# Products of 192 columns: from three fp32r terms to one plain fp32 matmul, and GpSimd without remainders

## What was changed

- `is_split(u)` names the units that are still split: part 0 of each head, and gate-up and down. They alone use the ring, in their own numbering (NTH), and hi_until and lo_until walk over them alone.
- Part 1 of each head, the output projection, the embedding, the embedding gate of layer 0 and the key-value projection become one plain fp32 matmul per product on the unit as landed. The first two of these read x_res (192 columns) and heads_mid; the gate reads xg and the key-value projection xk, both in fp32 without a second part. Their waits are `landed(u)` in place of `lo_done(u)`, and head 0's part 1 waits for res_landed too.
- With them go the remainders and rounded copies of the head outputs, of the embedding's input and of the gate's and key-value projection's inputs, and the bank sum at the gate (low_columns, ga_sum).
- GpSimd makes no remainder; VectorE makes them all. A weight unit that is not split frees its home only when PE has used it.
- w_left has 8 places in place of 6, those beyond the gate's data from U_GA0 on. The turned ring places are free from the end of down on, where before they came free during the gate and the key-value projection.

```diff
-def pool_splits(u):
-    return u % 4 == 3 or u in (U_GA0 + 5, U_KV + 1, U_KV + 2)
+def is_split(u):
+    return u % 4 < 2 if u < U_WO else U_GU0 <= u < U_GA0
+SPLIT = [u for u in range(UNITS) if is_split(u)]
+NTH = {u: i for i, u in enumerate(SPLIT)}
...
         def lo_done(u):
-            by_pool = sum(pool_splits(v) for v in range(u + 1))
-            return (lo_pool, by_pool) if pool_splits(u) else (lo_dve, u + 1 - by_pool)
+            return lo_ready, NTH[u] + 1
...
-                elif v is not None and v < U_PLAIN:
+                elif v is not None and is_split(v):
                     sp.wait_ge(*lo_done(v))
...
             def lo_until(u):
-                while next_unit[0] <= min(u, U_PLAIN - 1):
-                    v = next_unit[0]
-                    if not pool_splits(v):
-                        dve.wait_ge(hi_ready, v + 1)
+                while next_unit[0] < len(SPLIT) and SPLIT[next_unit[0]] <= u:
+                    v = SPLIT[next_unit[0]]
...
             add_down(2)
             add_down(3)
-            low(1, 2)
             squares(1, 2)
-            low(1, 3)
             squares(1, 3)
-            gain_low(2)
-            lo_until(U_GA0 + 6)
             norm(1)
             keep(1)
-            lo_until(U_KV)
...
+                    if h == 0 and part:
+                        pe.wait_ge(res_landed, 16)
                     for k in range(NT):
...
-                            pe.wait_ge(*lo_done(u))
+                            pe.wait_ge(*(landed(u) if part else lo_done(u)))
...
+                            if part:
+                                ins = pe.matmul(bank[:, 2 + m, 0:MAIN], raw_unit(u)[:, at_], x_res[:, k, :],
+                                                start=k == 0, stop=k == NT - 1)
...
-            ws_group(G_GA, U_GA0, NT, xm, lambda k: (xlo_r, 2 * NT + k + 1), ((y_r, 6),), 1)
-            ws_group(G_GA + 1, U_GA0 + 4, NT, xm, None, ((mean_r, 4), (var_r, 3)))
+            ws_plain(G_GA, U_GA0, NT, xg, lambda k: (xhi_r, 2 * NT + k + 1), ((y_r, 6),), 1)
+            ws_plain(G_GA + 1, U_GA0 + 4, NT, xg, None, ((mean_r, 4), (var_r, 3)))
```

More of the change, by code:

```diff
@@ L201, in trunk @@
         x_hi, x_lo = (cut(NT * S).rearrange("p (k s) -> p k s", k=NT) for _ in range(2))
-        cut = carver(parts, xk_start)
-        xk = cut(NT * 2 * XW).rearrange("p (k two s) -> p k two s", two=2, s=XW)
         x_raw = scratch[:, 0:NT * S].rearrange("p (k s) -> p k s", k=NT)
@@ L635, in high @@
                     c = C_G + NT * n + k
-                    act.activation(stream(n)[:, k, 0, 0:MAIN], x_res[:, k, :], ACT.Identity, scale=vec[:, c:c + 1]
+                    act.activation(high_part(n, k)[:, 0:MAIN], x_res[:, k, :], ACT.Identity, scale=vec[:, c:c + 1]
                                    ).then_inc(xhi_r, 1)
@@ L1056, in _ @@
             add_heads(1)
[L1057 removed]
+            low(0)
             add_heads(2)
             add_heads(3)
[L1060 removed]
+            low(1)
             squares(0, 1)
[L1062 removed]
+            low(2)
             squares(0, 2)
[L1064 removed]
+            low(3)
             squares(0, 3)
[L1066 removed]
             norm(0)
@@ L1115, in _ @@
             add_down(1)
-            low(1, 0)
-            low(1, 1)
             squares(1, 1)
@@ L1372, in _ @@
                 for part in range(2):
-                    cols = slice(0, S) if part == 0 else slice(M0, S)
                     if h:
@@ L1424, in ws_part @@
                         at_ = slice((k % 2) * 512 + m * P, (k % 2) * 512 + (m + 1) * P)
-                        width = x.shape[3]
-                        ins = product(bank[:, BANK[g] + m, column * width:(column + 1) * width], hi_part(u)[:, at_],
-                                      lo_part(u)[:, at_], x[:, k, 0, :], x[:, k, 1, :],
-                                      k == 0 and column == 0, k == kt - 1 and column == last)
+                        width = x.shape[2]
+                        ins = pe.matmul(bank[:, BANK[g] + m, column * width:(column + 1) * width],
+                                        raw_unit(u)[:, at_], x[:, k, :],
+                                        start=k == 0 and column == 0, stop=k == kt - 1 and column == last)
                 if ks[-1] % 2:
@@ L1486, in _ @@
                         to = bank[:, UP_BANKS[i][m // 2], m % 2 * MAIN:(m % 2 + 1) * MAIN]
-                        ins = product(to, hi_part(u)[:, at_], lo_part(u)[:, at_], pe0[:, k, 0, :], pe0[:, k, 1, :],
-                                      k == 0 and m % 2 == 0, k == PT - 1 and m % 2 == 1)
+                        ins = pe.matmul(to, raw_unit(u)[:, at_], p0_raw[:, k, :],
+                                        start=k == 0 and m % 2 == 0, stop=k == PT - 1 and m % 2 == 1)
                 ins.then_inc(unit_used, 1)
```

192 lines of the change are left out of this document (63 added, 129 removed).

## What the kernel has to compute

```
def reference(x, p, ...):
    for i in range(DEPTH):                      # DEPTH = 2
        if i < N_A:
            h = hgrn2_mixer(x, a_w_in[i], ...)   # proj = x @ w_in -> q, f, v, g; recurrence; rms norm; @ w_out
        else:
            k, v = shared_kv(x, kv_w, kv_b)      # x @ kv_w
            h = swa_sink_mixer(x, k, v, ...)
        x = layer_norm(ALPHA * x + h, ...)
        x = layer_norm(ALPHA * x + (silu(gate) * up) @ w_down, ...)          # gate, up = x @ w_gate_up, hidden 2816
        x = layer_norm(ALPHA * x + sigmoid(x @ w_gate + b_gate) * (p_i @ w_up), ...)
    return x
```

## Where the time went without the edit

| what | us |
|---|---|
| median of 3 runs | 635.89 |
| lowest, highest | 629.67, 638.63 |
| the profiled execution's own time | 628.3 |
| span of its slowest core (core 6) | 626.2 |
| spans of all cores | 619.1 to 626.2 |
| busy in that span: PE, DVE, ACT, POOL | 567.8, 414.6, 270.2, 162.0 |

### Its profile

The page is one execution under the profiler, slowest core; times in us unless marked ns, Lnnn a source line. Parts: engine busy times, 40 slices in busy tenths (PEclk is TensorE's granted clock), DMA queues, the critical chain, the costliest instruction groups (busy, mean ns, idle before and its releaser), DMA issues.

```text
span 626.2 us, 9482 instructions; the slowest of 8 cores (619.1 to 626.2 us)
## 1 busy us (share of the span) xinstructions
PE 567.8 (91%) x3598; PEld 474.9 (76%) x3598; DVE 414.6 (66%) x729; ACT 270.2 (43%) x453; POOL 162.0 (26%) x154
## 2 busy tenths in 40 slices
PE   6979999999999998699999999978579899999995
PEld 5868878889888998599989899978565666444363
DVE  3657687787786869999999998879982502000023
ACT  4606336245254356364746575533533305122144
POOL 0663033033032124653132232446440000000000
PEclk8989999999999998989999999999669769999998
DMA  8994242241241354357666579555259928999940
GB/s 241 317 324 133 65 136 69 67 135 56 81 135 38 99 179 124 135 177 227 203 201 217 186 239 299 167 170 168 68 153 313 334 109 286 315 343 340 315 181 17
DMA packets 32909, 115.26 MB, mean 184 GB/s; under 512 B 3552, under 2 KB 5216, under 8 KB 32864
## 3 DMA queue, kind: packets, MB, share of 16 engines
q1 hardware_dynamic: 32864, 114.66, 57.1%
HBM read 114.38 MB, written 0.26 MB: 183 GB/s over the span
## 4 chain that ended last, share of the span: by engine, by line
PE 55%; DVE 31%; ACT 5%; issue 4%; SPq 3%; DMA 2%; DVEq 0%; ACTq 0%
PE bank L1526 13%; DVE scratch L1079 7%; PE bank L1304 6%; PE bank L1303 6%; PE bank L1302 6%; DVE w_lo L820 6%; PE bank L1410 5%; PE bank L1332 4%; PE bank L1539 3%; DVE scratch L926 2%; DVE parts L969 2%; PE bank L1412 2%; PE bank L1309 2%; DMA w_raw<-weights 2%; DVE scratch L1083 2%
## 5 line engine op out<-in xcount | busy, mean ns | idle before, releaser
L1410 PE MATMUL bank<-parts,w_hi 128*128 128x388 f32 (+1 forms) x592 | 177.7, 371 | 14.8 <-DVE w_lo L820 12.1
L1412 PE MATMUL bank<-parts,w_lo 128*128 128x194 f32 (+1 forms) x592 | 150.8, 255 | 0.0
L1302 PE MATMUL bank<-parts,w_hi 128*128 128x192 f32 (+2 forms) x352 | 123.8, 352 | 15.1 <-DVE parts L969 10.1
L547 ACT ACTIVATE w_hi<-w_raw 128x1024 fp32r<-128x1024 f32 x120 | 121.1, 1049 | 14.9 <-PE bank L1412 9.1
L1410 PEld LDWEIGHTS bank<-parts,w_hi 128*128 128x128 f32 x592 | 114.1, 193 | 17.4 <-issue 15.4
L436 POOL TENSOR_TENSOR w_lo<-w_raw,w_hi 128x1024 fp32r<-128x1024 f32 x33 | 86.3, 2616 | 148.6 <-ACT w_hi L547 148.6
L820 DVE TENSOR_TENSOR w_lo<-w_raw,w_hi 128x1024 fp32r<-128x1024 f32 x87 | 116.0, 1355 | 8.2 <-ACT w_hi L547 7.9
L1412 PEld LDWEIGHTS bank<-parts,w_lo 128*128 128x128 f32 x592 | 115.8, 196 | 0.0
L1304 PE MATMUL bank<-parts,w_lo 128*128 128x192 f32 (+2 forms) x352 | 115.5, 328 | 0.0
L1303 PE MATMUL bank<-parts,w_hi 128*128 128x192 f32 (+2 forms) x352 | 115.3, 328 | 0.0
L1302 PEld LDWEIGHTS bank<-parts,w_hi 128*128 128x128 f32 x352 | 70.6, 201 | 19.0 <-issue 10.0
(11 more groups left out here) (209 smaller groups left out, 798.8 us busy)
## 6 DMA issues: line engine op xcount, KB each, us to landing
w_raw<-weights SPq DMA_DIRECT2D x164, 512.0 KB, 6.2
w_turns<-weights SPq DMA_DIRECT2D x30, 512.0 KB, 18.0
w_left<-weights SPq DMA_DIRECT2D x18, 512.0 KB, 14.7
scratch<-x_cols SPq DMA_DIRECT2D x4, 512.0 KB, 10.4
x_res<-x_cols SPq DMA_DIRECT2D x1, 768.0 KB, 21.4
out_cols<-scratch SPq DMA_DIRECT2D x2, 128.0 KB, 1.8
p_raw<-p_cols SPq DMA_DIRECT2D x1, 192.0 KB, 20.8
vec<-vec_cols SPq DMA_DIRECT2D x1, 83.0 KB, 11.8
```

Source lines behind the costliest of these rows:

```text
L547: act.activation(hi_part(v), raw_unit(v), ACT.Copy).then_inc(hi_ready, 1)
L1302: pe.matmul(to, hi_w, hi, start=start, stop=False)
L1410: pe.matmul(bank[:, BANK[g] + m, 0:2 * width], hi_part(u)[:, at_], both, start=k == 0, stop=False)
L1412: ins = pe.matmul(bank[:, BANK[g] + m, 0:width], lo_part(u)[:, at_], x[:, k, 0, :], start=False, stop=k == kt - 1)
```

## Expected

VectorE was taken to bound gate-up and the gate's surroundings, with heads nearly TensorE-bound. 628.3 + 3.5 - 5 - 1 - 12.5 - 18.5 = 594.8 us, scaled to 602 and given as 600, range 586 to 619.

## On the chip

Faster: a run takes 7.3% less time than it did.

| | before | after | |
|---|---|---|---|
| median, us | 637.26 (4 runs, 629.67 to 642.18) | 598.66 (4 runs, 588.45 to 664.49) | ratio 0.9275, 95% interval 0.9163 to 0.9387 |
| profiled run, its span, us | 628.3, 626.2 (core 6) | 590.08, 588.4 (core 1) | -37.8 in the span |
| once more beside the experiments, us | 628.3 (7 runs) | 588.92 (4 runs) | ratio 0.937, 0.9351 to 0.9388 |

In some executions of most kernels two or more cores ran at a lower granted clock (607.24 and 664.49 are such runs); ratios leave these executions out, and traces are read on cores without it. That the median lies 1.3 us from the 600 forecast is luck: in the terms of the profiled run the forecast was 594.8 and 590.08 came, and 600/635.89 = 0.944 is just above both intervals. The gain was larger than the sum.

The account below looks back on a forecast made before the run.

Parts of the forecast that it names:

- What bounds it: Kernel before: heads nearly TensorE-bound, gate-up groups and the surroundings of layer 0's embedding gate VectorE-bound; chain 31% VectorE, 55% TensorE.
- Plain product, 0.33 us: A 192-column plain fp32 product takes TensorE 0.33 us, as three terms do; the gate's 64 cost 0.05 more each.
- slower rival: Weight loads of plain products in long rows stand outside the streaming: 0.44 us each cancels the gain, 0.55 gives 662; chance 0.04.
- Start, +3.5: Head 0's part 1 waits for x_res until 30.9 us, then runs partly at low clock: 3.5 us lost, bounds +2.5 and +6.
- Heads, -5: Heads 2 to 7: L926 no longer held by GpSimd's remainder, 0.8 us gained in each of six; bounds -3 and -7.
- W_O, norm, gate-up and down, -13.5: Output projection and hand-over -1 us; first norm, gate-up and down -12.5, with the gate-up period falling from 10.09 to 9.28.
- VectorE without gaps: Sign expected in the changed kernel's profile: gate-up period 9.3 us with VectorE still showing no idle time.
- Gate and keys, -18.5: Layer 0's gate and key-value projection: six terms give -19.0, TensorE 0.5 against; third norm 32 us after down, not 51.
- no gap over 2 us: Sign expected in the profile: TensorE has no gap over 2 us between down and the key-value projection.
- DMA, 0: Weight transfers for the second layer have idle time to spare, so the earlier need for weights costs 0 us.
- GpSimd as rival: GpSimd's keep and sums still hold up VectorE, shrinking gains at both norms by 5 and 6 us: 606, scaled 613; chance 0.14.
- The scaling: The 594.8 us sum was multiplied by 635.89/628.3, median of three runs over the profiled run, giving 602.

Follow-up runs that it names:

- experiment 5: Also called a_xres_early: changed kernel with the x_res transfer issued ahead of head 1's weights; ratio to before 0.931 (0.9284 to 0.9336).
- b_dve_all: Kernel before with all remainders made by VectorE, none by GpSimd, products still three-term; no ratio, spans 600.8 to 604.4 us against 618.6 to 628.2 for before.
- Experiment 3: Kernel before with only layer 0's gate and the keys and values in plain fp32; ratio to before 0.966 (0.9638 to 0.9682).
- experiment 6: Changed kernel with 14 places for weights loaded ahead, not 18; ratio to before 0.939, beside 0.937 for the changed kernel on the same chip.
- experiment 7: Changed kernel with GpSimd's half of the gate's normalised residual begun later: ratio to before 0.9391; with the earlier x_res transfer too, 0.9324; unchanged repeat 0.937.
- experiment 8: Changed kernel with GpSimd's half of the normalised residual given to VectorE and ScalarE: ratio to before 0.944; with the earlier x_res transfer too, 0.9366.

## Afterwards

### Why the prediction was right, and where not

- **What bounds it.** Right: gate-up and the gate were VectorE's, and the chain's shift from 31 to 9% says so. GpSimd busy near 70: 66.3.
- **Plain product, 0.33 us.** Right: 16 in 5.36 us at the full clock, 0.335 (experiment 5). The slower rival, 0.44 and more for rows of them, is excluded.
- **Start, +3.5.** The first product came at 28.97 where 31 was said, since the transfer took 19.5 us. The cold stretch was longer than the 3.5 us counted. The first level at 40.53, where 41.2 stood. Up to the first mean-of-squares product (56.75 in before, 59.30 in after) the loss shrinks to 2.5, since before's own waits and low clock behind the first level went: 2.8, where 2.5 was said. So the step came out at its lower bound. The mechanism is shown by experiment 5, which takes it away.
- **Heads, -5: the term that was mis-sized.** Start and heads together were to give -1.5 and gave -4.8. A head's period went from 24.02 to 22.97 us, 1.05 where I said 0.8, and the gain came in seven intervals and not six: together 171.6 to 164.3 us, -7.3 and not -5. Counted were L926 and an estimated 0.3 at the next level. Taking only GpSimd's remainders away gives 5.8 of the stage's 10.1 us; of the remaining 4.3 a_xres_early shows 2.7 as the plain form's, which I had priced at nothing, and 1.6 as the wait behind head 0 that the late x_res covers. By what way the plain form gives the 2.7 is not shown; VectorE has two remainders and ScalarE two copies a head fewer than in b_dve_all.
- **W_O, norm, gate-up and down, -13.5.** -1.6 - 12.6 = -14.2. The sum held, two of its steps did not. The first of the ten periods of before was 12.5 us and the others 10.09, and it fell to 9.00: 3.5 us there, and 1.05 in each of nine more. For these I had said 0.8, from a period of 9.28: L1011's four take 1.41 and not 1.6, and the period is TensorE's own, 9.0. "VectorE without gaps" was barely so (9.81 of 10.00). Of the -4 for W_O and the first norm only 1.6 came: VectorE's half of the residual takes 3.2 us more there, as GpSimd's now starts beside it. In before GpSimd's half fell into the first gate-up group, where the four L1079 took 5.67 us; that its leaving is part of the 3.5 is argued and not shown.
- **Gate and keys, -18.5.** -18.4, and 32.3 us from down's end to L610 where 32 was said. Experiment 3 shows that form as the cause. The terms fit too: from the end of down to VectorE's half (L1032, L965), from there to the copy of the gate's result (L1160, L1078), from that to the second such copy, and on to the third norm the gain was 4.9, 4.0, 5.8 and 3.7 us, where the terms say 4.6, 3.9, 6.0 and 4.5. The "no gap over 2 us" held narrowly, 1.96 for GpSimd's last sum.
- **DMA, 0.** Right: PE has no wait for weights in the second layer, and experiment 6 takes four places away for 1.3 us, inside the intervals.
- **GpSimd as rival.** Its mechanism is real in the keep (2.45 and 2.93 against 0.96 and 1.25). The answer given to it, that this loss is in the numbers before already, is right at the gate (there L1034 and L1038 took 2.48 and 2.96 in before) and wrong at the first norm, where 3.2 us came in. The sum for these stages came out all the same. Moving GpSimd's half at the gate (experiment 7) gained nothing; removing it (experiment 8) gained 3.0 us at the first norm, of which 1.8 were left at the end of down, and nothing by the ratio.
- **The scaling.** I multiplied by 1.2% since the median of the three runs shown lay above the profiled one. Seven later runs of before have a median of 628.3, so the 1.2% was not the kernel's; the unscaled 594.8 was the number to hold against 590.08, 4.7 too high, of which heads are 3.3.

### What to carry to other kernels

When two engines share work and one of them is twice as fast at it, look at what the slow one does to the fast one's neighbours: a 2.6 us instruction on GpSimd that saved VectorE 1.2 us held it up for 2.1, and giving the work back shortened the stage by 8%. Read from the trace which instruction kinds grow beside it (same shape, other length), and price that, not the sharing. And when a change makes an early step read another buffer, move that buffer's transfer with it: 4 to 5 us here, for two lines. Work taken off one engine lands on another's list: look for what stands right behind it there.
